# Query tiles read in order in the maxima products, and the negative maxima placed by four transfers

## The chip, the cores and the metric

The kernel runs on one core of a Trainium2 chip. The metric is the device time of one execution in microseconds (us), as the median of several runs. The engines are TensorE (PE, with its weight loads shown apart as PEld), VectorE (DVE), ScalarE (ACT), GpSimd (POOL) and SyncE (SP), which here issues nearly all DMA transfers.

## The reference

One encoder layer on a sequence of 2048 tokens with 1024 features, in float32. The part that matters is the global attention of eight heads of 64 (two key heads, four query heads to each):

```
q = rmsnorm(q, gq); k = rmsnorm(k, gk)      # per head, then axial rotary
s = einsum('bkgqd,bksd->bkgqs', qblk, k) * scale
p = softmax(s, axis=-1)
o = einsum('bkgqs,bksd->bkgqd', p, v)
```

The softmax goes over all 2048 keys of a query. Around it stand the input projection, a windowed attention for the eight other heads, the output projection and a squared-ReLU FFN.

## The kernel before, in words

Five stages follow one another, each in a block of its own: project, attend_global, attend_window, mix_heads, ffn. The change is in attend_global.

Attend_global works in 32 chunks (TOTAL), each one head and 512 queries (QB). A chunk has eight units (UNITS), each of 256 keys. The operands are kept as high and low parts, so that products of reduced precision add up to nearly full float32. Scores are computed with the keys as weights: the PSUM tile s_ps has keys on the partitions and the 512 queries along the row. The largest score of each query must therefore be known before, and it is subtracted inside the product: q_max is a tile whose first 64 rows hold the low parts of the queries and whose row 64 (HD) holds the 512 negative maxima; the keys' tile has ones in that row.

The maxima come from products of their own, `max_products` (L724). There the queries are the weights: 128 of them at a time, against 1024 keys in two matmuls, so that a query's scores lie along the row of one partition. DVE takes the maximum of each such pair (`reduce`, L679). For one chunk there are four groups of queries t (QT = 4) and two pairs of keys for each, eight reductions in all; after the last, DVE joins them (L683) and writes the negated result to neg_max (L686), a tile of 128 partitions and four columns, one column for each group t. In the kernel before, group t is every fourth query (`q_all[:, n % QS, t::QT]`), so that partition p holds queries 4p to 4p+3, and one transfer with 16 bytes for each partition puts them in order into the row. This is `place_max` (L552).

The products for the maxima of a later chunk are interleaved with the units of the present one (`pair_of`). On PE a unit is: scores (L741, L742, four matmuls), weighing of the unit two before (L753, L760, four matmuls), two maxima products (L724), and in the fifth unit the sum of the chunk before (L766). ACT computes each unit's exponentials twice, once as the high part p_hi (L658) and once in full (L659); DVE subtracts them to the low part p_lo (`low`, L695). POOL adds up the p_hi of a chunk (L626, seven additions, then L630), and after the fifth unit's addition it combines the outputs of the chunk before (L612, L616).

SP's queue runs in program order. For each chunk: the query loads of three chunks ahead (L540, L541), the shift and denominators of the chunk before (L558, L560, L562), the store of that chunk's output (L567), which waits for POOL's L616, and then place_max for the next chunk, which waits for max_ready. PE's first scores of a chunk wait for the semaphore max_placed, and they also wait for the p_lo of the unit two before. DVE waits for max_placed before it overwrites neg_max two chunks on.

Of the kernel before, what the change touches and what calls it, by code (L numbers as in the profile page):

```python
# [21 lines left out]
F32 = mybir.dt.float32  # L22
# [5 lines left out]
P = 128  # L28
# [3 lines left out]
HD = 64  # L32
# [22 lines left out]
def at_least(eng, sem, value):  # L55

    if isinstance(value, int) and value <= 0:
        return
    eng.wait_ge(sem, value)
# [410 lines left out]
def attend_global(nc, a, scratch):  # L470
# [4 lines left out]
    QT = QB // P  # L475
# [3 lines left out]
    QS = 4  # L479
# [3 lines left out]
    with ExitStack() as ctx:  # L483
# [4 lines left out]
        q_all = sb("q_all", [P, QS, QB], F32R)  # L488
        q_max = sb("q_max", [P, QS, QB], F32R)
# [5 lines left out]
        neg_max = sb("neg_max", [P, 2, QT], F32R)  # L495
# [18 lines left out]
        max_placed = [sem(f"g_max_placed{s}") for s in range(2)]  # L514
# [9 lines left out]
        def pair_of(n, u):  # L524

            return n + (2 if u >= UNITS - EARLY else 1), (u + EARLY) % UNITS

        def first_bank(m):

            return (m_ps, s_ps[:, 0:2], s_ps[:, 2:4])[m % 3][:, 0:2]  # L530
# [5 lines left out]
        @block.sync  # L536
        def _(sp):
            def load_q(n):
                at_least(sp, scores_ready, UNITS * (n - QS + 1))
                sp.dma_start(q_all[:, n % QS].bitcast(F32), q_chunks[n // HC, n % HC]).then_inc(q_loaded[n % QS], 16)  # L540
                sp.dma_start(q_max[0:HD, n % QS].bitcast(F32), q_chunks[n // HC, n % HC, HD:2 * HD]).then_inc(q_loaded[n % QS], 16)  # L541

            def load_k(g):
                for half in (slice(0, HD), slice(HD, 2 * HD)):
                    sp.dma_start(kt[half, g, 0].bitcast(F32), scratch["k_t"][g, 0:HD]).then_inc(k_loaded[g], 16)

            def load_k_low(g):
                sp.dma_start(kt[0:HD, g, 1].bitcast(F32), scratch["k_t"][g, HD:2 * HD]).then_inc(k_low_loaded[g], 16)

            def place_max(n):  # L550
                sp.wait_ge(max_ready, n + 1)
                sp.dma_start(q_max[HD:HD + 1, n % QS].bitcast(F32).rearrange("o (p t) -> o p t", t=QT), neg_max[:, n % 2].bitcast(F32)).then_inc(max_placed[n % 2], 16)  # L552

            def shift(n):
                s = n % 2
                sp.wait_ge(oa_kept, n + 1)
                at_least(sp, summed, n - 1)
                sp.dma_start(o_down[0:HD, s], o_a[HD:2 * HD, s]).then_inc(shifted[s], 16)  # L558
                sp.wait_ge(ob_kept, n + 1)
                sp.dma_start(scratch["den"][0, n:n + 1], o_b[ONE_LOW:ONE_LOW + 1, s]).then_inc(den_stored[s], 16)  # L560
                if n > 0:
                    sp.dma_start(scratch["den"][1, n - 1:n], o_b[ONE_HIGH:ONE_HIGH + 1, s]).then_inc(den_stored[s], 16)  # L562

            def store(n):
                s = n % 2
                sp.wait_ge(summed, n + 1)
                sp.dma_start(o_chunks[n // HC, n % HC], o_sum[0:HD, s]).then_inc(o_stored[s], 16)  # L567

            load_q(0)
            load_k(0)  # L570
            load_q(1)
            load_k_low(0)
            sp.dma_start(v[:].bitcast(F32), scratch["v_glob"].rearrange("t p g c -> p t g c")).then_inc(v_loaded, 16)
            for g in range(NG):
                sp.dma_start(v_one[:, :, g, 0:HD].bitcast(F32), scratch["v_glob"][:, :, g, 0:HD].rearrange("t p c -> p t c")).then_inc(v_loaded, 16)
            load_q(2)
            for g in range(1, NG):
                load_k(g)
                load_k_low(g)
            place_max(0)  # L580
            for n in range(TOTAL):
                if n + 3 < TOTAL:
                    load_q(n + 3)
                if n > 0:
                    shift(n - 1)
                    store(n - 1)
                if n + 1 < TOTAL:
                    place_max(n + 1)
            shift(TOTAL - 1)
            store(TOTAL - 1)  # L590
            sp.wait_ge(ob_kept, TOTAL + 1)
            sp.dma_start(scratch["den"][1, TOTAL - 1:TOTAL], o_b[ONE_HIGH:ONE_HIGH + 1, TOTAL % 2]).then_inc(den_stored[TOTAL % 2], 16)
            for s in range(2):
                sp.wait_ge(o_stored[s], 16 * (TOTAL // 2))
                sp.wait_ge(den_stored[s], 32 * (TOTAL // 2))
# [78 lines left out]
        @block.vector  # L674
        def _(dve):
            def reduce(n, m):
                products = first_bank(m) if n == 0 else m_ps[:]
                dve.wait_ge(max_product, PAIRS * n + m + 1)
                nc.vector.tensor_reduce(part_max[:, m // (PAIRS // QT), m % (PAIRS // QT):m % (PAIRS // QT) + 1],  # L679
                                        products.rearrange("p b c -> p (b c)"), AX, ALU.max).then_inc(max_reduced, 1)  # L680
                if m == PAIRS - 1:
                    nc.vector.drain()
                    nc.vector.tensor_reduce(row_max[:], part_max[:], AX, ALU.max)  # L683
                    nc.vector.drain()
                    at_least(dve, max_placed[n % 2], 16 * (n // 2))
                    nc.vector.tensor_scalar(neg_max[:, n % 2], row_max[:], -1.0, None, ALU.mult).then_inc(max_ready, 1)  # L686

            def low(n, u):
                at = UNITS * n + u
                slot = at % SLOTS  # L690
                scored = s_ps[:, 2 * (u % 2):2 * (u % 2) + 2].rearrange("p b c -> p (b c)")
                dve.wait_ge(p_hi_ready, at + 1)
                dve.wait_ge(probs_ready, at + 1)
                at_least(dve, low_used, at - SLOTS + 1)
                nc.vector.tensor_tensor(p_lo[:, slot], scored, p_hi[:, slot].bitcast(F32), ALU.subtract).then_inc(p_lo_ready, 1)  # L695

            for m in range(PAIRS):
                reduce(0, m)
            for m in range(EARLY):
                reduce(1, m)  # L700
            for n in range(TOTAL):
                for u in range(UNITS):
                    if n > 0 or u > 0:
                        low(n if u else n - 1, (u - 1) % UNITS)
                    ahead, m = pair_of(n, u)
                    if ahead < TOTAL:
                        reduce(ahead, m)
            low(TOTAL - 1, UNITS - 1)

        @block.tensor  # L710
        def _(pe):
            def max_products(n, m):
                bank = first_bank(m) if n == 0 else m_ps
                t, c = m // (PAIRS // QT), 2 * (m % (PAIRS // QT))
                pe.wait_ge(q_loaded[n % QS], 32 * (n // QS + 1))
                pe.wait_ge(k_loaded[n // ITER], 32)
                if n == 0:
                    at_least(pe, max_reduced, m - 2)
                elif n == 1 and m == 0:
                    pe.wait_ge(max_reduced, PAIRS)  # L720
                else:
                    pe.wait_ge(max_reduced, PAIRS * n + m)
                for e in range(2):
                    last = nc.tensor.matmul(bank[:, e], q_all[:, n % QS, t::QT],  # L724
                                            kt[:, n // ITER, 0, (c + e) * NB:(c + e + 1) * NB], start=True, stop=True)
                last.then_inc(max_product, 1)

            def scores(n, u):
                at = UNITS * n + u
                g = n // ITER  # L730
                if u == 0:
                    pe.wait_ge(max_placed[n % 2], 16 * (n // 2 + 1))
                    pe.wait_ge(k_low_loaded[g], 16)
                if n == 0 and u < 2:
                    pe.wait_ge(filled, 1)
                    pe.wait_ge(max_reduced, PAIRS)
                at_least(pe, p_lo_ready, at - 1)
                for e in range(2):
                    keys = slice((2 * u + e) * P, (2 * u + e + 1) * P)
                    bank = s_ps[:, 2 * (u % 2) + e]  # L740
                    nc.tensor.matmul(bank, kt[:, g, 0, keys], q_all[:, n % QS], start=True, stop=False)  # L741
                    last = nc.tensor.matmul(bank, kt[0:HD + 1, g, 1, keys], q_max[0:HD + 1, n % QS], start=False, stop=True)  # L742
                last.then_inc(scores_ready, 1)
# [24 lines left out]
            for m in range(PAIRS):  # L768
                max_products(0, m)
# [1099 lines left out]
```

## Time and profile before

| what | value |
|---|---|
| median of 3 runs | 3031.06 us (3029.05 to 3032.88) |
| profiled execution, its own time | 3032.3 us |
| its span | 3030.7 us |
| PE busy | 2827.5 us, 93% |
| DVE busy | 1659.6 us, 55% |
| ACT busy | 1329.4 us, 44% |
| POOL busy | 910.1 us, 30% |
| attend_global in the span | from about 338 to 1090 us |

The shares are averages over five stages with different limits. The time of a run is a little over the span of its profile, since it holds what lies around the program.

### The profile page before, as it was taken

Reading aid. Unit: us, or ns where it says so; the run is one execution under the profiler, and the core shown is the slowest. Engines: PE = TensorE matmul, PEld = TensorE weight load, DVE = VectorE, ACT = ScalarE, POOL = GpSimd, SP = SyncE. Lnnn points to the kernel's source line nnn. Section 1 sums busy time; section 2 is a strip of 40 time slices with the busy share of each in tenths; the row PEclk is TensorE's granted clock in tenths of the full one; section 3 lists DMA queues with packets and bytes.
Section 4 is the critical chain, followed back from the end, with each engine's and each line's share of the span. In section 5 each row is a group of like instructions: output and inputs, shape, how many; then the busy total and the mean of one; then the engine's idle time right before and its main releaser. Section 6 shows DMA issues by size and latency. Waiting matters only on the chain. (4 is left out here: it accounts for less than half of the span.)

```text
span 3030.7 us, 38875 instructions
## 1 busy us (share of the span) xinstructions
PE 2827.5 (93%) x12978; PEld 2318.1 (76%) x12978; DVE 1659.6 (55%) x2193; ACT 1329.4 (44%) x1882; POOL 910.1 (30%) x683
## 2 busy tenths in 40 slices
PE   7999499999999969979969999999999999999998
PEld 5888377777777738958858888888888888888887
DVE  5666388888888838855534432354224542254322
ACT  3222177777777738953323322244223432233221
POOL 1221189999999945532200000000001000010000
PEclk9999699999999979989979999999999999999999
DMA  5333611111111022348873343343434343343432
GB/s 174 107 107 98 159 25 32 30 29 34 27 34 29 18 78 79 83 139 206 235 215 98 97 147 90 110 134 97 151 90 134 109 125 118 93 151 97 122 94 83
DMA packets 473643, 308.96 MB, mean 102 GB/s; under 512 B 62451, under 2 KB 440579, under 8 KB 473148
## 3 DMA queue, kind: packets, MB, share of 16 engines
q1 hardware_dynamic: 443484, 274.46, 32.2%
q0 software_dynamic: 6496, 19.42, 2.0%
q10 hardware_dynamic: 23552, 13.64, 1.5%
q8 instruction: 65, 1.06, 0.2%
q14 instruction: 46, 0.38, 0.0%
HBM read 236.79 MB, written 66.40 MB: 100 GB/s over the span
## 5 line engine op out<-in xcount | busy, mean ns | idle before, releaser
L1686 DVE TENSOR_TENSOR f_w_lo<-f_w_raw,f_w_hi 128x1024 fp32r<-128x1024 f32 x256 | 313.8, 1226 | 864.3 <-ACT f_w_hi L1638 864.1
L1638 ACT ACTIVATE f_w_hi<-f_w_raw 128x1024 fp32r<-128x1024 f32 x256 | 271.4, 1060 | 980.4 <-PE f_down L122 553.1
L626 POOL TENSOR_TENSOR p_sum<-p_sum,p_hi 128x1024 f32<-128x1024 f32 x192 | 458.9, 2390 | 33.1 <-issue 25.1
L120 PE MATMUL f_up<-f_h,f_w_hi 128*128 128x512 f32 x1024 | 400.9, 391 | 19.7 <-DMA f_h<-h_split 19.7
L120 PE MATMUL f_down<-f_act_hi,f_w_hi 128*128 128x512 f32 x1024 | 401.2, 392 | 0.0
L122 PE MATMUL f_up<-f_h,f_w_lo 128*128 128x512 f32 x1024 | 399.8, 390 | 0.0
L121 PE MATMUL f_up<-f_h,f_w_hi 128*128 128x512 f32 x1024 | 399.8, 390 | 0.0
L122 PE MATMUL f_down<-f_act_hi,f_w_lo 128*128 128x512 f32 x1024 | 398.8, 389 | 0.0
L121 PE MATMUL f_down<-f_act_lo,f_w_hi 128*128 128x512 f32 x1024 | 398.3, 389 | 0.0
L679 DVE TENSOR_REDUCE part_max<-m_ps 128x1 f32<-128x1024 f32 x251 | 306.8, 1222 | 116.9 <-PE m_ps L724 116.9
L1614 POOL TENSOR_TENSOR f_rstd<-f_var,f_half 128x4 f32<-128x4 f32 x4 | 5.1, 1285 | 1186.3 <-DVE f_var L1706 1186.3
L658 ACT ACTIVATE p_hi<-s_ps 128x1024 fp32r<-128x1024 f32 x256 | 263.6, 1030 | 219.3 <-PE s_ps L742 219.3
L695 DVE TENSOR_TENSOR p_lo<-s_ps,p_hi 128x1024 fp32r<-128x1024 f32 x256 | 310.5, 1213 | 11.6 <-ACT s_ps L659 9.4
L741 PE MATMUL s_ps<-q_all,kt 128*128 128x512 f32 x512 | 226.9, 443 | 48.4 <-DVE p_lo L695 30.3
L659 ACT ACTIVATE s_ps<-s_ps 128x1024 f32<-128x1024 f32 x256 | 262.2, 1024 | 0.0
L120 PEld LDWEIGHTS f_up<-f_h,f_w_hi 128*128 128x128 f32 x1024 | 193.0, 189 | 61.5 <-issue 17.5
L122 PEld LDWEIGHTS f_up<-f_h,f_w_lo 128*128 128x128 f32 x1024 | 193.0, 189 | 40.6
L121 PEld LDWEIGHTS f_up<-f_h,f_w_hi 128*128 128x128 f32 x1024 | 193.2, 189 | 39.8
L122 PEld LDWEIGHTS f_down<-f_act_hi,f_w_lo 128*128 128x128 f32 x1024 | 192.2, 188 | 40.5
L121 PEld LDWEIGHTS f_down<-f_act_lo,f_w_hi 128*128 128x128 f32 x1024 | 192.3, 188 | 39.4
L120 PEld LDWEIGHTS f_down<-f_act_hi,f_w_hi 128*128 128x128 f32 x1024 | 192.2, 188 | 38.8
L742 PE MATMUL s_ps<-q_max,kt 65*128 65x512 f32 x512 | 204.6, 400 | 0.0
(202 smaller groups left out, 4841.3 us busy)
## 6 DMA issues: line engine op xcount, KB each, us to landing
f_w_raw<-in_w_ffn_up SPq DMA_DIRECT2D x128, 512.0 KB, 4.1
f_w_raw<-in_w_ffn_down SPq DMA_DIRECT2D x128, 512.0 KB, 3.8
f_h<-h_split SPq DMA_DIRECT2D x32, 512.0 KB, 5.7
x_in<-in_x SPq DMA_DIRECT2D x16, 512.0 KB, 4.2
q_split<-q_out ACTq DMA_DIRECT2D x16, 512.0 KB, 3.3
q_turned<-w_raw SPq DMA_DIRECT2D x16, 512.0 KB, 3.4
q_all<-q_turned SPq DMA_DIRECT2D x32, 256.0 KB, 3.3
wq_in<-q_split SPq DMA_DIRECT2D x32, 256.0 KB, 2.8
```

The costliest lines, as they stand in the source:

```text
L120: nc.tensor.matmul(out, stat_hi, mov_hi, start=first, stop=False)
L121: nc.tensor.matmul(out, stat_hi, mov_lo, start=False, stop=False)
L122: return nc.tensor.matmul(out, stat_lo, mov_hi, start=False, stop=last)
L626: nc.gpsimd.tensor_tensor(p_sum[:, s], first, p_hi[:, (UNITS * n + u) % SLOTS].bitcast(F32), ALU.add).then_inc(added, 1)
L658: nc.scalar.activation(p_hi[:, slot], scored, ACT.Exp).then_inc(p_hi_ready, 1)
L659: nc.scalar.activation(scored, scored, ACT.Exp).then_inc(probs_ready, 1)
L679: nc.vector.tensor_reduce(part_max[:, m // (PAIRS // QT), m % (PAIRS // QT):m % (PAIRS // QT) + 1], products.rearrange("p b c -> p (b c)") ...
L695: nc.vector.tensor_tensor(p_lo[:, slot], scored, p_hi[:, slot].bitcast(F32), ALU.subtract).then_inc(p_lo_ready, 1)
L741: nc.tensor.matmul(bank, kt[:, g, 0, keys], q_all[:, n % QS], start=True, stop=False)
L742: last = nc.tensor.matmul(bank, kt[0:HD + 1, g, 1, keys], q_max[0:HD + 1, n % QS], start=False, stop=True)
L1638: nc.scalar.activation(w_hi[:, s], w_raw[:, s], ACT.Copy).then_inc(w_hi_made, 1)
L1686: nc.vector.tensor_tensor(w_lo[:, s], w_raw[:, s], w_hi[:, s].bitcast(F32), ALU.subtract).then_inc(w_lo_made, 1)
```

## The change

The maxima products take their queries in order: group t is now the 128 queries from 128t on, which lie side by side in the tile. Partition p of neg_max then holds queries p, 128+p, 256+p and 384+p, so the placing is done by four transfers, one for each group, each with 4 bytes from each of 128 partitions to 512 bytes of the row. Each adds 16 to max_placed, and the two waits on it count four times as far.

```
 def place_max(n):
     sp.wait_ge(max_ready, n + 1)
-    sp.dma_start(q_max[HD:HD + 1, n % QS].bitcast(F32).rearrange("o (p t) -> o p t", t=QT), neg_max[:, n % 2].bitcast(F32)).then_inc(max_placed[n % 2], 16)
+    for t in range(QT):
+        row = q_max[HD:HD + 1, n % QS, t * P:(t + 1) * P].bitcast(F32)
+        sp.dma_start(row.unsqueeze(2), neg_max[:, n % 2, t:t + 1].bitcast(F32)).then_inc(max_placed[n % 2], 16)
...
-    at_least(dve, max_placed[n % 2], 16 * (n // 2))
+    at_least(dve, max_placed[n % 2], 16 * QT * (n // 2))
     nc.vector.tensor_scalar(neg_max[:, n % 2], row_max[:], -1.0, None, ALU.mult).then_inc(max_ready, 1)
...
-    last = nc.tensor.matmul(bank[:, e], q_all[:, n % QS, t::QT],
+    last = nc.tensor.matmul(bank[:, e], q_all[:, n % QS, t * P:(t + 1) * P],
                             kt[:, n // ITER, 0, (c + e) * NB:(c + e + 1) * NB], start=True, stop=True)
...
-    pe.wait_ge(max_placed[n % 2], 16 * (n // 2 + 1))
+    pe.wait_ge(max_placed[n % 2], 16 * QT * (n // 2 + 1))
```

## Rows read from the trace of the kernel before

**Rows 1.** Busy time by stretch: us, PE, PEld, DVE, ACT, POOL, PEclk, DMA.

```profile
397.00:1055.00 658.00, 614.56 (x2450) 479.30 (x2448) 577.25 (x538) 492.04 (x539) 612.75 (x299) 1.00 0.13 30
1055.00:1090.00 35.00, 23.07 (x84) 15.30 (x84) 12.48 (x11) 20.03 (x24) 30.66 (x16) 0.90 0.09 20
```

**Rows 2.** Groups by line, 440 to 1100 us: shapes, count, busy, mean ns, idle.

```profile
L626 POOL TENSOR_TENSOR p_sum<-p_sum,p_hi 128x1024 f32<-128x1024 f32 x176 | 420.6, 2390 | 27.9 <-issue 23.8 <-ACT p_hi L658 4.1
...
L724 PEld LDWEIGHTS m_ps<-kt,q_all 128*128 128x128 f32 x446 | 120.9, 309 | 9.7
...
L753 PEld LDWEIGHTS oa_ps<-p_hi,v 128*128 128x128 f32 x468 | 86.6, 190 | 39.4 <-issue 21.0
```

**Rows 3.** Timeline of POOL, 709 to 733 us: start, duration, instruction, idle before.

```profile
709.42 1.29 POOL L630 TENSOR_TENSOR p_sum<-p_sum 128x512 f32<-128x512 f32 x1 [0.16 <-issue]
...
718.58 2.38 POOL L626 TENSOR_TENSOR p_sum<-p_sum,p_hi 128x1024 f32<-128x1024 f32 x1 [0.16 <-issue]
...
722.35 1.29 POOL L616 TENSOR_TENSOR o_sum<-o_half,o_b 64x512 f32<-64x512 f32 x1
723.80 2.38 POOL L626 TENSOR_TENSOR p_sum<-p_sum,p_hi 128x1024 f32<-128x1024 f32 x1 [0.16 <-ACT p_hi L658]
...
731.43 1.29 POOL L630 TENSOR_TENSOR p_sum<-p_sum 128x512 f32<-128x512 f32 x1 [0.16 <-issue]
```

**Rows 4.** Timeline of SP's DMA issues, 702 to 725 us.

```profile
702.18 0.60 SPq L552 DMA_DIRECT2D q_max<-neg_max  x1
704.06 0.36 SPq L540 DMA_DIRECT2D q_all<-q_turned  x1
...
723.66 0.49 SPq L567 DMA_DIRECT2D o_turned<-o_sum  x1
724.20 0.60 SPq L552 DMA_DIRECT2D q_max<-neg_max  x1
```

**Rows 5.** Timelines of DVE and POOL where L686 runs.

```profile
723.20 0.47 DVE L686 TENSOR_SCALAR neg_max<-row_max 128x4 fp32r<-128x4 f32 x1
...
392.72 0.82 DVE L686 TENSOR_SCALAR neg_max<-row_max 128x4 fp32r<-128x4 f32 x1
...
391.12 2.39 POOL L626 TENSOR_TENSOR p_sum<-p_sum,p_hi 128x1024 f32<-128x1024 f32 x1 [0.16 <-issue]
```

**Rows 6.** Instructions of neg_max, 440 to 1056 us: ns min/median/max, first and last.

```profile
L552 SPq DMA_DIRECT2D q_max<-neg_max x28: 596/596/656, 459.8 to 1054.7; - x28
...
DMA to landing us min/median/max: 2.0/2.0/2.1
```

**Rows 7.** Timelines of PE and PEld, 704 to 708 us.

```profile
704.79 0.63 PE L724 MATMUL m_ps<-kt,q_all 128*128 128x512 f32 x2
705.25 0.40 PE L741 MATMUL s_ps<-q_all,kt 128*128 128x512 f32 x1
...
705.15 0.19 PEld L741 LDWEIGHTS s_ps<-q_all,kt 128*128 128x128 f32 x1
...
707.86 0.19 PEld L741 LDWEIGHTS s_ps<-q_all,kt 128*128 128x128 f32 x1 [0.43 <-DVE p_lo L695]
```

**Rows 8.** Timelines of ACT and POOL: exponentials and the add that takes them.

```profile
717.06 1.03 ACT L658 ACTIVATE p_hi<-s_ps 128x1024 fp32r<-128x1024 f32 x1 [0.78 <-PE s_ps L742]
...
395.97 1.03 ACT L658 ACTIVATE p_hi<-s_ps 128x1024 fp32r<-128x1024 f32 x1 [1.52 <-PE s_ps L742]
...
397.07 2.40 POOL L626 TENSOR_TENSOR p_sum<-p_sum,p_hi 128x1024 f32<-128x1024 f32 x1 [1.04 <-ACT p_hi L658]
```

**Rows 9.** Instructions of neg_max in the whole span.

```profile
L686 DVE TENSOR_SCALAR neg_max<-row_max x32: 170/484/818, 359.4 to 1053.7; 128x4 fp32r<-128x4 f32 x32
L552 SPq DMA_DIRECT2D q_max<-neg_max x32: 517/596/697, 363.2 to 1054.7; - x32
...
DMA to landing us min/median/max: 1.9/2.0/10.4
```

**Rows 10.** Instructions of L212, the gain loads in the first stage.

```profile
L212 SPq DMA_DIRECT2D gain<-in_q_norm_a x8: 432/432/2210, 23.1 to 28.2; - x8
```

## The prediction

> **What bounds the kernel now.** The change touches only the global attention stage, so the first question is whether that stage can be read by itself. The table by stretches says where it lies: from 397 to 1055 us POOL is busy 612.75 of 658 us, PE 614.56, DVE 577.25, and at the end of the stage, 1055 to 1090, POOL still 30.66 of 35 [rows 1]. The stages end in barriers (each opens its own block), so whatever this stage gains or loses goes into the total in full, although the page's chain that ended last, which is mostly the FFN, never reaches back to it. The granted clock in the long stretch is 1.00, the 2.4 GHz level, before as, I expect, after.
>
> Next the grouped lines of the stage. An addition on POOL (L626) takes 2390 ns and there are seven per chunk of 512 queries, with three half-size ones of 1.29 us. The weight load of the maxima products (L724) takes 309 ns, where the load of the weighing products takes 190 for the same 128 columns [rows 2].
>
> Then POOL's timeline over one chunk. L630 starts at 709.42 and again at 731.43: a chunk takes 22.0 us. The gap ahead of each add is 0.16 us and is put down to issue, not to a wait, so POOL never stands still for data: seven adds of 2.39 + 0.16 us and 4.2 us for the three short ones with their gaps make the whole chunk [rows 3]. POOL sets the pace. What holds the others to that pace? Two links. First, SP: its store of a finished chunk (L567) starts at 723.66, when POOL's L616 has just ended (722.35 + 1.29), and place_max (L552), the step that is changed, is queued behind it at 724.20 [rows 3, 4]. Second, DVE: the 128x4 negation L686 takes 0.47 us at 723.20 and ends at 723.67, again at the end of L616; at 392.72 it takes 0.82 us and ends at 393.54, as a POOL add that began at 391.12 ends [rows 3, 5]. A four-element operation that lasts until POOL is through is waiting for POOL.
>
> Last the slack between place_max and the end of a POOL chunk, which decides this case. The transfer lands 2.0 to 2.1 us after its start [rows 6], so at 702.18 + 2.05 = 704.23. The first scores of the next chunk, which need it, load their weights at 705.15 [rows 4, 7]. A load that really waits starts about 0.04 us after its releaser, so **slack one is 0.88 us**. The second scores load at 707.86, after 0.43 us of waiting for DVE, which had nothing to do with place_max; that absorbs **slack two, 0.39 us** [rows 7]. From there to the fifth unit's exponentials no wait absorbs more: I followed them over PE, ACT and DVE and each step starts on the one before. These exponentials run from 717.06 to 718.09; POOL takes them up at 718.58. When POOL really waits it starts 0.07 us after (395.97 + 1.03 = 397.00, POOL at 397.07), so **slack three is 0.42 us** [rows 3, 8]. Together 1.69 us. Up to that much delay of the placed row POOL doesn't notice; above it each microsecond lengthens the chunk, because POOL's combine, the store and the next place_max follow it in a ring.
>
> **The change, part by part.** (a) *Weights in order.* The 309 ns load should become one of about 190 ns, as for the tiles read in order [rows 2]. The cover is the matmul in flight: two maxima products and the scores that follow start at 704.79 and 705.25, 0.46 us for two, and that is the spacing of the other pairs too (two matmuls every 0.46 us make the unit's ten 2.3 us) [rows 7]. So I cost the edit at nothing. Were the cover gone, each unit would show 0.12 us, 0.96 us a chunk. The nearest rule is in the Trainium skill, "TensorE: Matmul & The Clock Gate", section "LDWEIGHTS (loading the stationary operand)": the time goes by the number of columns alone. The trace disagrees, 309 against 190 ns for the same 128 columns; by the rule there would be nothing to save, by the row there is, behind a cover.
>
> (b) *Four transfers instead of one.* Each L552 now takes SP 0.596 us when it follows another issue, 0.517 at its shortest, and an issue queued behind another starts 0.04 us after it (L567's 0.49 from 723.66, L552 at 724.20) [rows 4, 6, 9]. Same 128 elements a transfer, only 4 bytes instead of 16, so nothing says that the issue gets cheaper. The bounds: ten gain loads in a row take 0.432 us each (L212), spacing 0.47; the longest L552 took 0.697, spacing 0.74 [rows 9, 10]. I take 0.64, L552's own, since it already stands behind another issue. The last of the four then starts, and lands, 3 x 0.64 = 1.92 us later (bounds 1.42 and 2.22). That the 4-byte pieces cross more slowly isn't shown by a row; the transfer moves 2 KB and its time is nearly all fixed, so I add nothing.
>
> (c) *What is behind.* 1.92 against 1.69 us of slack: 0.23 us a chunk pass to POOL. Behind place_max in SP's queue stand the query loads of three chunks ahead (L540 starts at 704.06, would start near 704.8) and the shift of the chunk before: both have several microseconds. The engine that waits for the row is PE, and behind its wait stand the weighing products and the maxima products of that unit, which is what slack two and three describe. DVE's wait before L686 looks two chunks back and is long satisfied.
>
> (d) *First chunks.* The first row lands 10.4 us after issue, since it is queued behind the value loads, and PE waits for it [rows 9]; three more small transfers behind it I put at 0.3 us (an estimate; they are queued already, so the issue is hidden). In the second chunk POOL still stands idle before an add, 1.04 us [rows 8], so there the slack is larger and nothing passes.
>
> Sum: 30 chunks (2 to 31) x 0.23 = 6.9, plus 0.3 for the first = 7.2 us. The profiled execution took 3032.3 us around its span of 3030.7: 3039.5 for its like. The median of the three runs is 1.2 us lower, 3031.06: **3038.3 us**. With both bounds of the issue spacing: 1.42 stays inside the slack, 0.3 us, 3031.4; 2.22 gives 0.53 x 30 + 0.3 = 16.2, 3047.3.
>
> **The rivals.** *Hidden (3031 to 3036).* The issue is nearer to L212's 0.47 us, or my slacks are 0.1 us too small; then POOL goes on at 22.03 us a chunk. For it: the two sums are only 0.23 us apart. Against it: L552's own row. It decides below a spacing of 0.56 us (1.69 / 3). Chance 0.27.
>
> *DVE caught behind a POOL add (about 3100).* When POOL waits for the exponentials, PE and DVE run 0.42 us later against POOL than now, so L686 is ready at about 723.20 + 0.42 = 723.62, where POOL's L616 ends at 723.64 and the next add starts at 723.80 [rows 3, 5]. If it comes later than that start by anything, it waits for the whole add, 2.38 us. The row then is ready at 726.18 instead of 723.67, its transfers start at 726.2 instead of 724.2, and 2.0 + 1.92 - 1.69 = 2.2 us a chunk pass on: 30 x 2.2 = 67 us, 3098. The margin is 0.18 us in steps that repeat closely, so I give it 0.10. The Trainium skill, "SBUF — State Buffer", section "SBUF: two separate sides", says of the port pair of VectorE and GpSimd that whoever starts first holds it "for the whole instruction; the other fully blocks". The trace agrees: 0.82 us with an add in flight, 0.17 at its shortest [rows 5, 9]. By that rule the cliff is real; by the rows I stay on the near side.
>
> *Weight loads count (3010, faster).* If POOL's spans in the profile were loose and PE with its strided loads were the pace, 0.96 us x 30 = 29 us come back and outweigh the 8: 3031 + 8 - 29 = 3010. It decides if a matmul behind a strided load starts late; 0.46 us for two says it doesn't [rows 7]. Chance 0.05.
>
> **From cases to numbers.** Forecast 0.58 (between 3037 and 3048), hidden 0.27, cliff 0.10, faster 0.05. 0.2%, 6 us, is about what a measurement of this kernel can tell from no change. So faster 0.05, same 0.30 (the hidden case and a thin edge of the forecast), slower 0.65. The range 3030.5 to 3049 takes in the hidden case and the upper bound, and leaves out the cliff and the faster case.
>
> **What would show it.** Four L552 issues of 0.6 us, 0.64 apart. Chunk spacing (L630 to L630) 22.25 to 22.3 us. POOL's add of the fifth unit with a small wait for ACT. The first scores of a chunk waiting for DMA, about 1 us later than now. L686 shorter, near 0.2 us. L724 loads at 190 ns and nothing faster for it. Wrong: spacing still 22.03 (issues cheaper), or L686 at 2 us and more (the cliff).

## The result and the profile after

The changed kernel took 3037.61 us in the median of 20 runs (3033.42 to 3054.65), the kernel before 3029.97 in its 20 of the same series (3025.81 to 3033.98). The ratio is 1.0032 with a 95% interval of 1.0024 to 1.0041: slower by 0.3%, where 3038.3 had been forecast. Five of the 20 runs lie at 3041 to 3055 us, above all the others; nothing like it shows in the runs of the kernel before. That is a finding of its own, taken up with the last experiments. The line numbers after are two higher than before from place_max on (L552 is now L554, L724 is L726 and so on).

SP's timeline of the changed kernel, one chunk, with the transfers that answer to [rows 4]:

```profile
702.66 0.49 SPq L569 DMA_DIRECT2D o_turned<-o_sum  x1
703.19 2.53 SPq L554 DMA_DIRECT2D q_max<-neg_max  x4
705.76 0.59 SPq L540 DMA_DIRECT2D q_all<-q_turned  x1
...
724.83 0.49 SPq L569 DMA_DIRECT2D o_turned<-o_sum  x1
725.36 2.53 SPq L554 DMA_DIRECT2D q_max<-neg_max  x4
```

Four issues fill 2.53 us where one filled 0.60. From one L554 group to the next it is 22.17 us here; over the chunks 3 to 30 the mean spacing is 22.21, against 22.03 before.

POOL's timeline of the changed kernel, the rows that answer to [rows 3]:

```profile
710.40 1.29 POOL L632 TENSOR_TENSOR p_sum<-p_sum 128x512 f32<-128x512 f32 x1 [0.16 <-issue]
711.91 2.39 POOL L628 TENSOR_TENSOR p_sum<-p_hi 128x1024 f32<-128x1024 f32 x1 [0.22 <-ACT p_hi L660]
714.64 2.39 POOL L628 TENSOR_TENSOR p_sum<-p_sum,p_hi 128x1024 f32<-128x1024 f32 x1 [0.34 <-ACT p_hi L660]
717.19 2.39 POOL L628 TENSOR_TENSOR p_sum<-p_sum,p_hi 128x1024 f32<-128x1024 f32 x1 [0.16 <-issue]
719.75 2.38 POOL L628 TENSOR_TENSOR p_sum<-p_sum,p_hi 128x1024 f32<-128x1024 f32 x1 [0.17 <-ACT p_hi L660]
...
732.58 1.29 POOL L632 TENSOR_TENSOR p_sum<-p_sum 128x512 f32<-128x512 f32 x1 [0.16 <-issue]
```

POOL, which never waited before, now waits for ACT ahead of the second add of a chunk (the third unit's), 0.34 us where 0.16 is its plain gap. That is the 0.18 us by which the chunk is longer.

PEld's timeline of the changed kernel, where the placed row is waited for, against [rows 7]:

```profile
705.73 0.41 PEld L726 LDWEIGHTS m_ps<-kt,q_all 128*128 128x128 f32 x2
707.16 0.19 PEld L743 LDWEIGHTS s_ps<-q_all,kt 128*128 128x128 f32 x1 [1.02 <-DMA q_max<-neg_max]
```

Two loads for the maxima products now take 0.41 us and not 0.54, and a wait of 1.02 us for the transfer has appeared in front of the first scores. The waits of the whole stretch, 440 to 1063 us (us in total, times, longest):

```profile
PEld s_ps L743 <- DMA q_max<-neg_max: 30.3, 29, 1.5
POOL p_sum L628 <- ACT p_hi L660: 21.4, 86, 0.4
```

And DVE's negation, with the transfers (instructions of neg_max, 440 to 1063 us), against [rows 6, 9]:

```profile
L554 SPq DMA_DIRECT2D q_max<-neg_max x112: 586/601/608, 458.9 to 1060.5; - x112
L688 DVE TENSOR_SCALAR neg_max<-row_max x28: 170/171/172, 458.3 to 1058.0; 128x4 fp32r<-128x4 f32 x28
```

The 4-byte transfers take SP 601 ns each, and the negation no longer waits for POOL: 171 ns. It now starts about 0.05 us before L618 ends, where it started 0.46 us before L616's end in the first kernel: PE and DVE run 0.4 us later against POOL.

### The profile page after: what moved, and what is told of

The parts are those of the page before. It is cut to its first block and busy times, and to the rows that moved or that the text cites. A ratio compares the mean times of both kernels' runs of the same rounds, so it can differ in the third digit from the quotient of the medians.

```text
span 3034.5 us, 38971 instructions
## 1 busy us (share of the span) xinstructions
PE 2824.7 (93%) x12978; PEld 2279.9 (75%) x12978; DVE 1647.3 (54%) x2193; ACT 1328.9 (44%) x1882; POOL 908.8 (30%) x683
## 3 DMA queue, kind: packets, MB, share of 16 engines
q8 instruction: 65, 1.06, 0.2%
```

## The experiments

All were timed beside the kernel before, on the same chip; counts of semaphores that follow from an edit are left out of the cuts of code. "Spacing" is the time from one chunk's half-size add on POOL, or from one place_max, to the next, as a mean over the chunks in the steady middle.

**e1_weights_alone**: the weights in order, the transfer as it was.

```
- ...tensor_scalar(gain[:, 0:8], gain[:, 0:8], SCALE, ...)
+ ...tensor_scalar(gain[:, 0:8], gain[:, 0:8], SCALE / 32, ...)
- last = nc.tensor.matmul(bank[:, e], q_all[:, n % QS, t::QT],
+ last = nc.tensor.matmul(bank[:, e], q_all[:, n % QS, t * P:(t + 1) * P],
```

> The queries in order as weights, the row placed by the one transfer of before. The row is then filled in the wrong order, and so that the exponentials stay finite the queries' gain is 32 times smaller; neither changes an instruction's size. Ring theory (POOL sets 22.03 us a chunk, the load of weights is covered): L724 loads 189 instead of 309 ns, L630 spacing 22.03 us, ratio to before 1.000 within 0.001. Rival, weight loads count: up to 0.96 us a chunk less, ratio 0.990. Rival, the cost of the change sits in the weights (a conflict of contiguous reads): ratio 1.002 to 1.003.

Measured: 1.0001 (0.9992 to 1.0010), spacing 22.02. The grouped lines of this kernel, 440 to 1055 us, to be held against [rows 2]:

```profile
L724 PE MATMUL m_ps<-kt,q_all 128*128 128x512 f32 x446 | 138.2, 391 | 0.0
...
L724 PEld LDWEIGHTS m_ps<-kt,q_all 128*128 128x128 f32 x446 | 83.7, 188 | 19.2
```

The load falls from 309 to 188 ns, and the time stays. PEld's busy time fell by 37 us for these loads alone (120.9 to 83.7), and nobody had waited for it. This half of the change is worth nothing.

**e2_four_strided**: the other half alone.

```
+ places = q_max[HD:HD + 1, n % QS].bitcast(F32).rearrange("o (p t) -> o p t", t=QT)
  for t in range(QT):
+     sp.dma_start(places[:, :, t:t + 1], neg_max[:, n % 2, t:t + 1]...)
- ...q_all[:, n % QS, t * P:(t + 1) * P]
+ ...q_all[:, n % QS, t::QT]
```

> Weights every fourth query as before, but the row placed by four transfers, one for each column, each with 4-byte pieces 16 bytes apart in the row. Ring theory: all of the change's cost is here, spacing 22.2 us as in the changed kernel, time 3035 to 3039, ratio 1.002 to 1.003. Rival, the weights carry the cost or a gain hides part of it: ratio 1.000, or 1.01 if the contiguous loads had saved something in the changed kernel.

Measured: 1.0024 (1.0014 to 1.0034), 3036.41 us, spacing 22.22. The whole cost is in the transfers, whether the 4-byte pieces lie side by side in the row or 16 bytes apart, and whether the weights are read in order or not.

**e3_two_transfers** and **e4_five_transfers**: fewer and more.

```
# e3: a transfer for each pair of groups, weights with stride 2
  for h in range(0, QT, 2):
      row = q_max[HD:HD + 1, n % QS, h * P:(h + 2) * P].bitcast(F32)
      sp.dma_start(row.rearrange("o (p j) -> o p j", j=2), neg_max[:, n % 2, h:h + 2]...)
# e4: one more, ahead of the four
+ spare = q_max[HD + 32:HD + 33, n % QS, 0:P].bitcast(F32)
+ sp.dma_start(spare.unsqueeze(2), neg_max[:, n % 2, 0:1]...)
```

> Two transfers with 8-byte pieces, the weights every second query. The row lands 0.64 us later than before, under the slack of 1.7 us. Ring theory: spacing 22.03, no DMA wait at the first scores, ratio 1.000. Rival, each transfer costs its part (a linear price of a third of the change's cost): spacing 22.09, ratio 1.001; the spacing in the trace tells them apart where the time can't.

> The changed kernel with one transfer more ahead of the four, of the same shape, into a row of q_max that nothing reads. The row lands 0.64 us later than in the changed kernel, and nothing absorbs it now. Ring theory: spacing 22.2 + 0.64 = 22.85 us, 24 us over before, about 3054, ratio 1.008. Rival, a linear price for each transfer: 22.27, 3037 to 3040, ratio 1.003. Rival, the scatter of the changed kernel comes from something else than the ring: the runs scatter as its runs do, with some 10 to 17 us above the rest.

Measured: two transfers 0.9998 (0.9989 to 1.0007), spacing 22.02; five 1.0097 (1.0082 to 1.0113), 3058.45 us, spacing 22.86. POOL's timeline with five transfers, over two half-size adds:

```profile
722.46 1.28 POOL L634 TENSOR_TENSOR p_sum<-p_sum 128x512 f32<-128x512 f32 x1 [0.16 <-issue]
724.60 2.39 POOL L630 TENSOR_TENSOR p_sum<-p_hi 128x1024 f32<-128x1024 f32 x1 [0.86 <-ACT p_hi L662]
727.37 2.40 POOL L630 TENSOR_TENSOR p_sum<-p_sum,p_hi 128x1024 f32<-128x1024 f32 x1 [0.37 <-ACT p_hi L662]
...
745.32 1.28 POOL L634 TENSOR_TENSOR p_sum<-p_sum 128x512 f32<-128x512 f32 x1 [0.16 <-issue]
```

The four points are a knee and no line: 1 and 2 transfers 22.03 and 22.02, 4 transfers 22.21, 5 transfers 22.86. The fifth costs 0.65 us a chunk, one issue (0.60 + 0.04) in full. The linear price, which said 22.27 for five, falls. The time was forecast at about 3054 and is 4 us more; 30 x 0.83 = 25 us of the 29 over the kernel before are in the spacing, and the rest stays open.

**e5_place_first**: the changed kernel with place_max ahead of the store.

```
  shift(n - 1)
+ place_max(n + 1)
  store(n - 1)
- place_max(n + 1)
```

> The changed kernel with one step moved: SP issues the four transfers ahead of the store of the chunk before (L567 in the first kernel), so they wait for DVE's maxima alone and start some 0.4 us earlier. Ring theory: the delay drops from 0.17 us above the slack to 0.2 below it, the spacing is back at 22.03 to 22.05 us, ratio 1.000. Rival, the cost lies in the number of transfers or in their bytes wherever they stand: spacing 22.2, ratio 1.0024.

Measured: 1.0006 (0.9998 to 1.0015), spacing 22.04. SP's timeline:

```profile
721.27 2.44 SPq L554 DMA_DIRECT2D q_max<-neg_max  x4
723.75 0.60 SPq L569 DMA_DIRECT2D o_turned<-o_sum  x1
```

DVE's negation and POOL's combine in the same chunk:

```profile
720.75 0.49 DVE L689 TENSOR_SCALAR neg_max<-row_max 128x4 fp32r<-128x4 f32 x1
```

```profile
719.93 1.29 POOL L619 TENSOR_TENSOR o_sum<-o_half,o_b 64x512 f32<-64x512 f32 x1
```

Four transfers are still issued, and they cost nothing that can be measured. They don't stand behind the store any more, but the ring isn't open here: the negation again ends with POOL's L619 (721.24 and 721.22), so POOL's combine still releases the row. The transfers start 0.06 us after its end instead of 0.56. With it, and with a first issue that is 0.1 us shorter, the row's delay against the first kernel falls from 1.90 us to 1.3, under the slack of 1.7. A price for each transfer wherever it stands is refuted; what costs is the part of the delay above the slack. In e13 below, without the negation, the transfers start 0.97 us before POOL's combine ends; there the ring is open.

**e6_after_two_more**: is the cliff there?

```
  nc.vector.tensor_reduce(row_max[:], part_max[:], AX, ALU.max)
  nc.vector.drain()
+ nc.vector.tensor_reduce(row_max[:], part_max[:], AX, ALU.max)
+ nc.vector.drain()
+ nc.vector.tensor_reduce(row_max[:], part_max[:], AX, ALU.max)
+ nc.vector.drain()
```

> The changed kernel with L685's small reduction (0.16 us and its drain) run three times instead of once, so the negation L688 becomes ready about 0.48 us later, after POOL has begun its next add instead of 0.2 us before. Port theory (the cliff of the prediction): the negation waits for that whole add and takes 2 us and more in each chunk, the transfers start 2.0 us later, spacing 24.2 us, about 3095, ratio 1.02. Rival, no port between them: the negation stays at 0.17 us, the 0.48 us are covered by the store that place_max stands behind, spacing 22.2 to 22.4, 3037 to 3043.

Measured: 1.0302 (1.0288 to 1.0315), 3119.51 us, spacing 24.98. Timelines of POOL and then of DVE:

```profile
713.69 1.28 POOL L618 TENSOR_TENSOR o_sum<-o_half,o_b 64x512 f32<-64x512 f32 x1
715.13 2.35 POOL L628 TENSOR_TENSOR p_sum<-p_sum,p_hi 128x1024 f32<-128x1024 f32 x1 [0.16 <-issue]
```

```profile
714.70 0.16 DVE L685 TENSOR_REDUCE row_max<-part_max 128x4 f32<-128x8 f32 x1
714.93 0.16 DVE L687 TENSOR_REDUCE row_max<-part_max 128x4 f32<-128x8 f32 x1
715.17 0.16 DVE L689 TENSOR_REDUCE row_max<-part_max 128x4 f32<-128x8 f32 x1
715.40 2.10 DVE L692 TENSOR_SCALAR neg_max<-row_max 128x4 fp32r<-128x4 f32 x1
```

Less than half a microsecond of small work turned into 82 us. The negation comes at 715.40, the add began at 715.13, and it ends at 717.50 with the add (717.48). Without the two reductions it would have come at 714.93, 0.2 us before the add. The rival's mechanism is real and the changed kernel runs 0.2 us beside it.

The mean spacing of 24.98 hides two kinds of chunk. Three chunks in a row, from one place_max to the next (us, busy time of PE, PEld, DVE, ACT and POOL, granted clock, DMA):

```profile
668.13:692.25 24.12, 20.68 (x82) 14.96 (x82) 21.31 (x21) 16.45 (x18) 20.47 (x10) 1.00 0.13 28
692.25:717.53 25.28, 22.03 (x82) 16.15 (x82) 21.26 (x21) 16.45 (x18) 20.46 (x10) 0.93 0.13 27
717.53:743.20 25.67, 22.06 (x82) 16.16 (x82) 21.30 (x21) 16.45 (x18) 20.46 (x10) 0.93 0.12 26
```

Where the granted clock stays at 1.00 (2.4 GHz), in 10 of 28 chunks, a chunk takes 24.12 us: 2.09 more than in the kernel before, as forecast (24.2, or 2.2 more). In the other 18 the clock falls for a few us to the 1.2 GHz level, after PE has stood idle 3.0 us waiting for DVE's low parts, and the chunk takes 25.2 to 25.7 us. So 2.09 us a chunk are the negation's wait, and another 0.86 on average (18 x 1.33 / 28) the clock, which the forecast left out. The same idle time stands in the chunks without a fall (3.05 us at 669.28); what decides between them stays open. The three small reductions in the same place don't wait (0.16 us each).

**e8_no_negation** and **e10_changed_again**: where does the scatter come from?

```
# e8
- nc.gpsimd.memset(kt[HD:HD + 1, :, 1, :].bitcast(F32), 1.0)
+ nc.gpsimd.memset(kt[HD:HD + 1, :, 1, :].bitcast(F32), -1.0)
...
- nc.vector.tensor_reduce(row_max[:], part_max[:], AX, ALU.max)
- nc.vector.drain()
- nc.vector.tensor_scalar(neg_max[:, n % 2], row_max[:], -1.0, None, ALU.mult).then_inc(max_ready, 1)
+ nc.vector.tensor_reduce(neg_max[:, n % 2], part_max[:], AX, ALU.max).then_inc(max_ready, 1)
+ nc.vector.drain()
```

> The changed kernel without the negation: the last reduction writes the maxima themselves, and the keys' row of ones is a row of minus ones, so the same is computed. The operation that waits for POOL's port is gone. Ring theory: the transfers stand behind the store, so nothing starts earlier; spacing stays 22.2 us, ratio 1.0024. Port theory for the scatter of the changed kernel (3045 to 3055 in 4 of 20 runs, a chunk caught now and then): no run lies above 3042. Rival, DVE is in the ring: spacing 22.0 to 22.1, ratio 1.001.

> The changed kernel again, on the chip and in the rounds of the others. Ring theory: ratio 1.0024 (30 chunks x 0.18 us and 2 us less at the ends), spacing 22.2. If the scatter is its own (port theory), some of its runs lie at 3045 to 3055 while those without the negation don't; if it was that chip's, neither shows it.

Measured: without the negation 1.0039 (1.0023 to 1.0055), median 3037.02 of 7 runs, two of them at 3048.4 and 3051.7; the changed kernel again 1.0025 (1.0015 to 1.0036), 3036.22, one of 8 runs at 3041.2. Of the other kernels without slack, e2 has no long run in 9 and e4 none in 4. The spacing in both profiles is 22.23 and 22.22. My theory for the scatter, chunks caught at the cliff, falls: it stays when the operation that could be caught is gone.

**e11_halves_before**, **e12_halves_changed**, **e13_halves_place_first**: a cheaper POOL, on the kernel before, on the changed one, and on the changed one with place_max first. The edits of e8 go with these, and are left out below.

```
- nc.gpsimd.tensor_tensor(p_sum[:, s, 0:QB], p_sum[:, s, 0:QB], p_sum[:, s, QB:], ALU.add).then_inc(added, 1)
...
- nc.tensor.matmul(ob_ps[:], ones_high[:], p_sum[:, n % 2, 0:QB], start=alone, stop=alone).then_inc(sum_used, 1)
+ nc.tensor.matmul(ob_ps[:], ones_high[:], p_sum[:, n % 2, 0:QB], start=alone, stop=False)
+ nc.tensor.matmul(ob_ps[:], ones_high[:], p_sum[:, n % 2, QB:], start=False, stop=alone).then_inc(sum_used, 1)
...
- if u == 4 and n > 0:
+ if u == 6 and n > 0:
      total(n - 1, False)
```

> The kernel before with less on POOL: its half-size addition of each chunk (1.29 us and 0.16 of gap) is left to PE, which adds the sum's second half in a matmul more, and that sum stands in the seventh unit, where PE waits 1.2 us for DVE, instead of in the fifth, which delays the next unit; the negation is gone as in the run before (maxima times a row of minus ones). The result is the same. Theory: POOL's own chunk falls to 20.6 us, the loop of PE and DVE, which I put at 21.2 to 21.5, becomes the bound, and the ring over one transfer is 20.3. Spacing 21.2 to 21.6, 13 to 25 us less, ratio 0.992 to 0.996. Rival, the loop of PE and DVE is already at 22.0 or gets longer by the matmul: ratio 0.999 to 1.005.

> The same edits on the changed kernel. Ring theory: the ring over four transfers is 22.2 us and none of these edits shortens it, so it stays at 22.2 us, about 3035, ratio 1.001 to 1.0025, and the four transfers now cost 0.6 to 1.0 us a chunk against e11_halves_before instead of 0.18. Rival, the four transfers have a fixed price of some 6 us: it follows e11_halves_before down and lies 6 us above it.

> The same with the four transfers issued ahead of the store. They wait then for DVE's maxima and not for POOL, so the ring is open: spacing as in e11_halves_before, 21.2 to 21.6, ratio 0.992 to 0.996, faster than both kernels of the case. Rival, a ring over DVE and the four transfers takes over: spacing 21.7 to 22.0, ratio 0.997 to 0.999.

Measured: e11 0.9995 (0.9986 to 1.0004), spacing 22.10; e12 1.0030 (1.0017 to 1.0042), 3037.88; e13 0.9996 (0.9988 to 1.0005), spacing 22.05. The gain that I had hoped for isn't there, and so e12 can't show that the price of the transfers grows. PE's timeline of e11 says why:

```profile
701.42 1.02 PE L763 MATMUL ob_ps<-p_sum,g_ones_high 128*128 128x512 f32 x2
702.28 1.02 PE L764 MATMUL ob_ps<-p_sum,g_ones_high 128*128 128x512 f32 x2
```

Each of the two products is two passes of 0.43 us; together they take 1.7 us of PE, more than the 1.2 us for which PE stood idle there, and DVE waits 1.6 us for the maxima products behind them.

**e14_half_left_out**: the same with POOL's half-size add left out and nothing put in its place.

```
# on e11_halves_before
- nc.tensor.matmul(ob_ps[:], ones_high[:], p_sum[:, n % 2, QB:], start=False, stop=alone).then_inc(sum_used, 1)
- if u == 6 and n > 0:
+ if u == 4 and n > 0:
```

> The kernel before without POOL's half-size addition and with nothing in its place (half of the denominator's terms are left out), without the negation, the sum on PE where it was. POOL's own chunk is then 20.6 us and PE has no more to do than before. If POOL sets the pace of the first kernel and the loop of PE and DVE is shorter, as the prediction has it, the spacing of the chunks falls to 21.4 to 21.8 us, 7 to 18 us less, ratio 0.994 to 0.998, and the 22.1 us of e11_halves_before were its longer sum on PE. Rival: the loop of PE and DVE takes 22.0 us itself and POOL's full row was only as long as it: spacing 22.0, ratio 1.000.

Measured: 0.9966 (0.9952 to 0.9979), 3018.57 us, spacing 21.78. So POOL did set the pace of the first kernel, with little behind it: when it is relieved of 1.45 us, the loop of PE, DVE and ACT takes over after 0.25. This run leaves out the negation too, so what each of the two omissions gave isn't separated; that POOL set the pace rests on its own rows as well, without a wait in [rows 3] and with one here. POOL now waits in each chunk:

```profile
693.96 1.29 POOL L612 TENSOR_TENSOR o_half<-o_a,o_down 64x512 f32<-64x512 f32 x1
...
705.49 2.38 POOL L626 TENSOR_TENSOR p_sum<-p_hi 128x1024 f32<-128x1024 f32 x1 [0.88 <-ACT p_hi L656]
...
715.72 1.29 POOL L612 TENSOR_TENSOR o_half<-o_a,o_down 64x512 f32<-64x512 f32 x1
```

**The scatter, by the trace of e12.** The profiled execution of e12 was one of the long ones: 3055.66 us. Its POOL timeline, at the first add of two chunks, the second of them after a late row:

```profile
698.66 2.39 POOL L628 TENSOR_TENSOR p_sum<-p_hi 128x1024 f32<-128x1024 f32 x1 [1.64 <-ACT p_hi L658]
...
722.77 2.39 POOL L628 TENSOR_TENSOR p_sum<-p_hi 128x1024 f32<-128x1024 f32 x1 [3.26 <-ACT p_hi L658]
```

The adds are 24.1 us apart and not 22.2. The DMA view of the 4 us around the landing of the row behind the second (queues, and the median us from issue to landing of the transfers issued in the window), and the same view one chunk earlier:

```profile
q8 instruction: 1, 0.02, 1.6%
q14 instruction: 1, 0.01, 0.9%
...
q_max<-neg_max SPq DMA_DIRECT2D x2, 0.5 KB, 2.9
```

```profile
q1 hardware_dynamic: 587, 0.29, 34.7%
...
q_max<-neg_max SPq DMA_DIRECT2D x2, 0.5 KB, 2.0
```

In the first window a packet of the instruction queue q8, 16 KB and 1.0 us long, runs while the small pieces pass, and a packet of 8 KB and 0.56 us of a second instruction queue, q14; in the second window there is neither. I went through all placed rows from the third chunk on, taking a row as late when it landed more than 2.15 us after its last issue. In e12 ten of 30 are late, by 1.0 to 1.9 us, and at each of the ten a q8 packet was in flight; no row was on time with one beside it. In the profiles of the changed kernel, of e10 and of e2 no row is late and no q8 packet meets one. In e14, where one transfer lands 1.06 us before the load that needs it (median), eleven are late by up to 1.3 us, ten of them beside a q8 packet and the eleventh beside one of q14; the chunks of the ten take 21.75 to 21.80 us all the same, and its five runs lie within 1.3 us of each other. In e3, e5, e8 and e13 one row each is late, by 0.2 to 0.6 us, each with a q14 packet in flight, though other rows met one and were on time. That these packets, which bring the engines' code, delay the row is read from these meetings; no run moved them on purpose.

The q8 packets number 65 in every profile and come about every 33 us, one and a half chunks. In the changed kernel's profile those that come near a row start 2.6 to 3.8 us after its last issue, when it has landed; in e12's they start 1.0 to 1.7 us after it. Once one meets a row, therefore, about every third chunk's does. A kernel with slack doesn't notice; the changed one has none. In e12 seven of the ten chunks with a late row are longer by about what the row was late, 1.0 to 2.0 us. The other three (from 481.76, 573.98 and 802.98 on) are 3.0 to 3.2 us longer for rows 1.5 to 1.6 us late, and in these alone the granted clock fell:

```profile
573.98:599.39 25.41, 22.89 (x85) 16.44 (x84) 18.87 (x18) 16.36 (x19) 19.23 (x10) 0.93 0.12 27
599.39:621.63 22.24, 21.53 (x86) 15.30 (x85) 18.87 (x18) 16.40 (x19) 19.26 (x10) 1.00 0.15 31
```

In that chunk PE had stood idle 2.0 us for the row before the clock fell to the 1.2 GHz level. The ten rows are late by 14.8 us together and their chunks longer by 19.8, against 18 us by which this execution is above its fellows. That this is also what made the changed kernel's own long runs is argued from this, not shown: none of them was profiled. What decides whether packet and row fall together stays open.

## Why the prediction was right

- **The ring and its slack.** I read 1.69 us from three waits. The last landing is now 1.93 us later by the issues and 0.03 earlier by the flight (2.02 against 2.05), 1.90 in all, and the chunk is 0.18 us longer: the slack was 1.72. Two transfers stay under it, four pass it, a fifth adds its 0.65 in full, and four that start half a microsecond earlier after POOL's combine (e5) cost nothing. This is shown.
- **The issue.** 0.64 us was taken from L552 itself, 0.64 measured. The lower bound, the gain loads' 0.47, was the wrong neighbour, and would have said "no change".
- **4-byte pieces.** Taken as no slower than 16-byte ones: they land within 0.03 us of the same time.
- **The weights.** 309 to 188 ns, and nothing gained: shown by e1. With a stride of two elements (e3) the load takes 194 ns; of the three strides tried only that of four elements costs much.
- **POOL's waits.** I said the fifth unit's add would wait; it is the third unit's that waits longest, 0.34 us, and the fifth's only 0.17. Both had the same slack before: on average the adds began 0.50 and 0.49 us after the end of their exponentials, where an add that waits begins 0.08 after. The third comes first, takes the wait, and leaves the fifth next to none. The sum stays as it was.
- **The sum.** 30 x 0.18 = 5.4 us against 6.9 forecast, since 1.92 - 1.69 was 0.05 too much. The stage is 3.4 us longer in the two profiles (756.5 against 753.1). From the second place_max to the 32nd it is 5.1 more, but the second comes 1.3 us earlier after the start of the stage, and 0.4 come back behind the last. That 1.3 needn't be the change's: over all profiles here the second place_max lies 52.6 to 55.9 us after the start, and the first kernel's profile is near the late end. The medians, 7.6 and 7.0 us apart in two series, lie some 2 us above the 5.4. That fits with single late rows, and isn't shown.
- **The first chunk.** The 0.3 us can't be found: the first row landed 0.1 us later. Its 10.4 us were also read wrongly. The value loads had landed at 363.45, when the row was being issued (363.20); what it lands behind are the next query and key loads, the last of them at 373.39, the row at 373.60.
- **The rivals.** "Hidden" was close: at an issue spacing of 0.58 us it would have been so (1.72 and the 0.03 of the flight, over three). "Weight loads count" is refuted by e1. The cliff exists, 0.2 us away, as the Trainium skill, "SBUF — State Buffer", section "SBUF: two separate sides", has it for an exclusively held port pair: the trace agrees, 2.10 us for an operation of 0.17. Its price was right for the negation's wait (2.09 us a chunk against 2.2), and left out the clock (e6).

No version beats the kernel before by more than can be measured. The two that keep the queries in order or nearly so without cost are e3 (0.9998) and e5 (1.0006).

## What to carry to other kernels

A transfer that follows another engine's work in a queue and is waited for by the work that feeds that engine is part of a ring; add up the waits along the ring, and extra time is free up to that sum and costs in full beyond it. Count the transfers of such a step by the queue's issue time (0.64 us here), not by their bytes, and take a row of the same kind for it. Before splitting a step, see whether it can be moved ahead of what it stands behind. Slack that no mean shows is also what absorbs single late transfers, and a short operation just ahead of a shared port can turn 0.3 us of delay into two. Where PE is made to wait for 2 or 3 us, look at the granted clock of each chunk before explaining a mean: it may hold two kinds of chunk.

## What the runs showed of the hardware

- A 16 KB packet of the instruction queue q8 takes 0.9 to 1.4 us (e12). A placed row in flight beside one landed 1.0 to 1.9 us late in e12 (ten of ten) and 0.8 to 1.3 in e14 (ten of ten).
- The granted clock fell to the 1.2 GHz level behind 3.0 us of idle time of PE in 18 of 28 chunks of e6, and those took 25.2 to 25.7 us against 24.1; in e12 it fell in three of the ten chunks with a late row.
- A 128-column load of weights takes 188 ns with elements side by side, 194 with a stride of 8 bytes and 309 with a stride of 16.
- A DVE negation of 128x4 elements waits for POOL's instruction in flight (2.10 us in e6), a DVE maximum reduction of 128x8 elements doesn't (0.16 us in the same place).
- Four transfers of 128 pieces of 4 bytes keep SP busy for 2.53 us and land 2.0 us after their issues, like one of 16-byte pieces.
